# A decoder layer on eight cores: attention interleaved with the dense products, scheduled per engine, with pre-tiled weights and a new start

## What was changed

- A `schedule` pass reorders each engine's operations before they are emitted. It is a list scheduler with a cost for each operation: it looks some operations ahead on each queue and takes the one that can start first. Operations made by `either` (some casts and PSUM copies) have a ScalarE and a VectorE form, and the pass picks the engine.
- The host lays the weights out as 33 blocks of 128 x 4096, and x in blocks of the same kind, so that each load is one contiguous row per partition; the first v' block is in two column halves, and the first pieces of x and of this block come through f32 staging and a cast on VectorE and ScalarE.
- The order of stages is new: v', u with the spatial products, k and v, then q. Attention's 32 steps are interleaved with the second half of q, the gMLP gate and branch, and half of the attention gate and branch. The output product is interleaved with the rest of these and with the up product.
- The mask is added by VectorE in the same instruction that takes the maximum; the v' bias is added by VectorE from a tile that one f32 product spreads over the partitions (before, two products with a row of ones for each half); the copies of k to the other 64 partitions are written by ScalarE (before, DMA).
- Sigmoid becomes a tanh with its factor of 2 carried into the layer norm's epsilon and the residual; a layer norm's scaling and affine part are two VectorE operations; the very last block's sums are cut into column pieces.

The core of the diff:

```diff
+    def schedule(self):
+
+        look = {"pe": 16, "act": 8, "dve": 12, "pool": 6, "sp": 3}
...
+            best = None
+            for e in ENGS:
+                held = False
+                cand = [(pos, o, e) for pos, o in enumerate(left[e][:look[e]])]
+                if e in ("act", "dve"):
+                    f = "dve" if e == "act" else "act"
+                    cand += [(pos, o, f) for pos, o in enumerate(left[f][:look[f]]) if o.alt is not None]
+                for pos, o, home in cand:
+                    if o.dma and held and e == "pool":
+                        continue
+                    held = held or o.dma
+                    at = free[e]
...
+                    if o.table is not None and o.table != table:
+                        at += 1.3
+                    key = (at + 0.06 * pos + (0.05 if home != e else 0.0), pos)
+                    if best is None or key < best[0]:
+                        best = (key, at, e, pos, o, home)
...
+            if home != e:
+                o.eng = e
+                o.fn, o.cost = o.alt
...
+        self.schedule()
...
+    xt_d = din("xt", [2 * NG, 128, 4096])
+    xh_d = din("xh", [NG, 128, 1024])
+    wst_d = din("wst", [NW, 128, 4096])
...
-            stream += [((g, "zv", i), col_chunk(w_in_v, 2560 + i * 512)) for i in range(2)]
...
+            stream += [(g, "zv", 0), (g, "zv", 1), (g, "zu", 0), (g, "zu", 1), (g, "kv", 0), (g, "q", 0), (g, "q", 1)]
+            stream += [(g, "gb", i) for i in range(4)]
+            stream += [(g, "ga", i) for i in range(4)]
+            stream += [(g, "o", 0), (g, "o", 1)]
...
+        stage = [(reg1[:, 0:1024], Buf("stage0")), (reg1[:, 1024:1536], Buf("stage1"))]
+        ld(stage[0][0], xt_d[0][:, 0:1024], [stage[0][1]])
+        ld(stage[1][0], wst_d[0][:, 0:512], [stage[1][1]])
...
+        rowz, ones1 = lnbuf[0:1, 0, :], lnbuf[0:1, 1, 0:128]
...
+        cp(xflat[0][:, 0:1024], stage[0][0], [stage[0][1]], [B_x[0][0]])
+        act(ring[0][:, 0:512], stage[1][0], AF.Copy, [stage[1][1]], [B_ring[0][0]])
+        for kp in range(1, 4):
+            first(xflat[0], xt_d[0], kp, 1024, B_x[0])
+            first(ring[0], wst_d[0], kp, 512, B_ring[0])
+        for kp in range(4, 8):
+            first(ring[0], wst_d[0], kp, 512, B_ring[0])
...
+        def fb(e):
+            e.matmul(ps[:, 6, :], lhsT=ones1, rhs=rowz[:, 0:512], start=True, stop=True)
+            return e.matmul(ps[:, 7, :], lhsT=ones1, rhs=rowz[:, 512:1024], start=True, stop=True)
+        timed(P.op("pe", fb, reads=[B_ln], writes=[B_ps[6], B_ps[7]]), 1.8)
+        cp(bzv, flat2(6), [B_ps[6], B_ps[7]], [B_bzv])
...
-                        e.matmul(o, lhsT=ones_row, rhs=rows[0:1, half * 512:(half + 1) * 512], start=True, stop=False)
-                        e.matmul(o, lhsT=ones_row, rhs=rows[0:1, 1024 + half * 512:1024 + (half + 1) * 512], start=False, stop=False)
...
+                tt(zt, flat2(b2), bzv, ALU.add, [B_ps[b2], B_ps[b2 + 1], B_bzv], bzt)
+                act(zt, zt, AF.Gelu_apprx_tanh, bzt, bzt)
...
+                    for half in range(2):
+                        hk = 2 * c_ + half
+                        pr = slice(half * 64, half * 64 + 64)
+                        po = slice(64 - half * 64, 128 - half * 64)
+                        for i, pd in enumerate((pr, po)):
+                            act(kdT[pd, hk, t0:t0 + n], ps[pr, b, 0:n], AF.Identity, [B_ps[b], C["bcol"]], [B_kd[hk][ip + 3 * i]], bias=bcol[pr, 48 + hk:49 + hk])
...
+            def gate_unit(kind, e_, th):
+                w, bw = w8p((g, kind, e_ // 2), 0)
+                b = bank()
+                mm8(ps[:, b, :], lambda k: w[:, k, (e_ % 2) * 128:(e_ % 2 + 1) * 128], lambda k: xp[th][:, k, :],
+                    bw + B_x[th], [B_ps[b]])
+                tg, btg = h1(9 + rot("tg", 3))
+                c0 = (0 if kind == "ga" else 8) + e_
+                act(tg, ps[:, b, :], AF.Tanh, [B_ps[b], C["hgate"]], btg, bias=hgate[:, c0:c0 + 1], scale=0.5)
...
+            def branch_unit(kind, e_, th):
+                w, bw = w8p((g, kind, e_ // 2), 1)
+                b = bank()
+                src, bs_ = (sgT, B_sg[th]) if kind == "gb" else (attnT, B_at[th])
+                mm8(ps[:, b, :], lambda k: w[:, k, (e_ % 2) * 128:(e_ % 2 + 1) * 128], lambda k: src[:, th, k, :], bw + [bs_], [B_ps[b]])
+                tg, btg = gate.pop((kind, e_, th))
+                if kind == "gb":
+                    stt(mixb[:, th, e_, :], tg, 1.0, ps[:, b, :], ALU.add, ALU.mult, btg + [B_ps[b]], [B_mb[e_][th]])
+                else:
+                    stt(tg, tg, 1.0, ps[:, b, :], ALU.add, ALU.mult, btg + [B_ps[b]], btg)
+                    tt(mixT[:, th, e_, :], tg, mixb[:, th, e_, :], ALU.add, btg + [B_mb[e_][th]], [B_mT[th]])
...
+            units = [(th, hk, b) for th in range(2) for hk in range(4) for b in range(4)]
...
-                            e.matmul(ps[:, b2 + b_, cb * 256:(cb + 1) * 256], lhsT=identb[:], rhs=mask_t[:, 0:256], start=True, stop=False)
...
+                            r = e.matmul(ps[:, b_, cb * 256:(cb + 1) * 256], lhsT=qT[base:base + 64, th, hq // 2, bb * 128:(bb + 1) * 128],
+                                         rhs=kdT[base:base + 64, hk, blk * 128:blk * 128 + 256], start=True, stop=True)
...
-                P.op("dve", lambda e: e.tensor_reduce(out=stt[:, 0:1], in_=Sall, axis=AX.X, op=ALU.max),
...
+                o = P.op("dve", lambda e: e.tensor_tensor_reduce(
+                    out=ms.rearrange("p (j s) -> p j s", j=4), in0=flat2(0).rearrange("p (j s) -> p j s", j=4),
+                    in1=masks[:, mi, :].unsqueeze(1).broadcast_to([128, 4, 256]), scale=1.0, scalar=-3.0e38, op0=ALU.add, op1=ALU.max,
+                    accum_out=mx[:, bb:bb + 1]), reads=[B_ps[0], B_ps[1], C["masks"]], writes=bms + [B_amx[ai]])
+                o.cost = 1.43
+                stt(mx[:, 4 + bb:5 + bb], mx[:, bb:bb + 1], -0.125, negsk4[:, hk:hk + 1], ALU.mult, ALU.min, [B_amx[ai], C["sinks"]], [B_amx[ai]])
...
+                act(p16, ms, AF.Exp, bms + [B_amx[ai]], bpt, bias=mx[:, 4 + bb:5 + bb], scale=0.125)
...
+                either(pts.bitcast(BF16), ps[:, b, :].bitcast(BF16), [B_ps[b]], bpts)
...
+            todo = dense + gas
+            per = len(dense + gas[:6]) / NT
...
+                    att_S(t)
+                nxt = min(int(round((t + 1) * per)), len(todo))
+                part = todo[done:nxt]
+                done = nxt
+                cut = (len(part) + 1) // 2
...
+                if 0 <= t - 2 < NU:
+                    att_T(t - 2)
...
+            def ln_affine(r, br, s, out, bout):
+                t = lst[:, s, :]
+                stt(r, r, t[:, 12:13], lnbuf[:, 0, :], ALU.subtract, ALU.mult, br + [B_st[s], B_ln], br)
+                stt(out, r, t[:, 15:16], lnbuf[:, 1, :], ALU.mult, ALU.add, br + [B_st[s], B_ln], bout)
...
+                        for ip, (c0, n) in enumerate(((0, 512), (512, 256), (768, 256))):
```

More of the change, by code:

```diff
@@ L29 @@
 DFF = 4096
+NEG = -1.0e30
 class Buf:
@@ L92, in alias_after @@
             nb.readers = nb.readers + acc
+    def schedule(self):
+        look = {"pe": 16, "act": 8, "dve": 12, "pool": 6, "sp": 3}
+        seen_after = {"pe": 0.3, "act": 0.2, "dve": 0.15, "pool": 0.2, "sp": 0.2}
+        left = {e: list(self.ops[e]) for e in ENGS}
+        order = {e: [] for e in ENGS}
+        free = {e: 0.0 for e in ENGS}
+        done = {}
+        wire = 0.0
+        table = None
+        while True:
+            best = None
[10 more added lines that the diff above has]
+                    at = free[e]
+                    for d in o.deps:
+                        t = done.get(d)
+                        if t is None:
+                            at = None
+                            break
+                        at = max(at, t if d.dma else t if d.eng == e else t + seen_after[d.eng])
+                    if at is None:
+                        continue
+                    if o.table is not None and o.table != table:
[3 more added lines that the diff above has]
+                        best = (key, at, e, pos, o, home)
+            if best is None:
+                break
+            _, at, e, pos, o, home = best
+            del left[home][pos]
+            if home != e:
+                o.eng = e
+                o.fn, o.cost = o.alt
+            order[e].append(o)
+            if o.table is not None:
+                table = o.table
+            if o.dma:
+                free[e] = at + (0.9 * o.ndma if e == "pool" else 0.45)
+                wire = max(wire, at + 1.0) + o.cost
+                done[o] = max(wire, at + 2.2)
+            else:
+                free[e] = at + o.cost
+                done[o] = free[e]
+        assert not any(left.values())
+        self.ops = order
+        return max(done.values())
@@ L305, in nstat3 @@
[L305 to L315, removed]
@@ L333, in build_program @@
[L333 to L340, removed]
@@ new lines, in build_program @@
```

(214 more changed lines are left out.)

1233 lines of the change are left out of this document (544 added, 689 removed).

## What the kernel has to compute

```
h   = x @ W_in + b_in                 # (4, 4096, 1024) -> q 1024 | k 256 | v 256 | u 1024 | v' 1024 | gate_a 1024 | gate_g 1024
y_a = sliding_window_attention(q, k, v, sinks) @ W_a   # 16 heads of 64, 4 kv heads, window 128, a sink per head
y_g = (gelu(u) * (tril(W_s) @ LN(gelu(v')) + b_s)) @ W_g   # per chunk of 128 tokens, 8 groups
mix = sigmoid(gate_a) * y_a + sigmoid(gate_g) * y_g
x1  = LN(a * x + mix @ W_out)                          # a = 2 ** 0.25
y   = LN(a * x1 + relu(x1 @ W_up)**2 @ W_down)         # 1024 -> 4096 -> 1024
```

## The kernel as it stood

| what | before |
|---|---|
| median of 3 runs | 1307.96 us |
| the runs | 1290.25, 1307.96 and 1406.62 us |
| span of the profiled execution, slowest core | 1276.8 us (its own end-to-end time is not listed apart) |
| spans of the eight cores | 1265.9 to 1276.8 us |
| TensorE busy | 1129.9 us (88%), 6344 products |
| VectorE, ScalarE, GpSimd busy | 581.7, 423.1 and 166.7 us |
| chain that ended last | TensorE 69%, VectorE 15%, DMA 6%, ScalarE 4% |
| mean granted TensorE clock, core 7 | 0.954 |

### Its profile

The page is one execution under the profiler, slowest core; times in us unless marked ns, Lnnn a source line. Parts: engine busy times, 40 slices in busy tenths (PEclk is TensorE's granted clock), DMA queues, the critical chain, the costliest instruction groups (busy, mean ns, idle before and its releaser), DMA issues.

```text
span 1276.8 us, 18351 instructions; the slowest of 8 cores (1265.9 to 1276.8 us)
## 1 busy us (share of the span) xinstructions
PE 1129.9 (88%) x6344; PEld 531.1 (42%) x6344; DVE 581.7 (46%) x965; ACT 423.1 (33%) x542; POOL 166.7 (13%) x348
## 2 busy tenths in 40 slices
PE   1978879999987899999988887999998979999992
PEld 0445533444433344444434454344443434444441
DVE  3038833623236344443651785354232834543356
ACT  0448834321225420131133784442111643003211
POOL 2010002110012010100341000220100201010033
PEclk9989969999999999999989997999999999999997
DMA  9990000856576271494149600073556446229012
GB/s 156 152 190 2 2 1 1 104 67 90 71 119 139 48 113 20 78 156 64 50 112 204 84 2 1 1 84 49 66 83 86 130 66 95 37 52 164 16 50 82
DMA packets 90398, 98.61 MB, mean 77 GB/s; under 512 B 2498, under 2 KB 76610, under 8 KB 89796
## 3 DMA queue, kind: packets, MB, share of 16 engines
q0 software_dynamic: 83328, 73.93, 42.3%
q1 hardware_dynamic: 6980, 23.52, 5.3%
HBM read 161.79 MB, written 8.39 MB: 133 GB/s over the span
## 4 chain that ended last, share of the span: by engine, by line
PE 69%; DVE 15%; DMA 6%; issue 5%; ACT 4%; POOL 1%; SPq 1%; DVEq 1%; POOLq 0%; ACTq 0%
PE ps L937 18%; PE ps L823 17%; PE ps L997 12%; PE ps L513 8%; PE ps L754 5%; DVE stat L629 5%; PE ps L866 2%; DMA y<-scr 2%; DMA xres<-x 1%; DMA regB<-regB 1%; DVE scr L1012 1%; DMA scr<-wsT 1%; PE ps L617 1%; DVE scr L476 1%; DVE scr L474 1%
## 5 line engine op out<-in xcount | busy, mean ns | idle before, releaser
L937 PE MATMUL ps<-regC,ring 128*128 128x512 bf16 x1024 | 225.3, 382 | 18.7 <-ACT regC L916 14.1
L997 PE MATMUL ps<-ring,regA 128*128 128x512 bf16 x1024 | 221.7, 379 | 9.8 <-DVE regA L947 9.8
L946 ACT ACTIVATE scr<-ps 128x512 f32<-128x512 f32 x128 | 76.5, 597 | 266.1 <-PE ps L937 222.1
L937 PEld LDWEIGHTS ps<-regC,ring 128*128 128x128 bf16 x1024 | 100.5, 98 | 141.9 <-issue 24.1
L947 DVE SCALAR_TENSOR_TENSOR regA<-ps,scr 128x512 bf16<-128x512 f32 x128 | 88.5, 692 | 149.4 <-ACT scr L946 145.0
L997 PEld LDWEIGHTS ps<-ring,regA 128*128 128x128 bf16 x1024 | 99.9, 98 | 131.6 <-issue 11.7
L513 PE MATMUL ps<-xT_s,ring 128*128 128x512 bf16 x512 | 121.9, 399 | 4.9 <-ACT regB L548 4.9
L823 PE MATMUL ps<-xT_s,ring 128*128 128x512 bf16 x512 | 115.7, 379 | 0.0
L834 DVE TENSOR_TENSOR scr<-ps,scr 128x512 f32<-128x512 f32 x32 | 22.1, 691 | 147.7 <-ACT scr L831 147.7
L629 DVE TENSOR_REDUCE stat<-ps 128x1 f32<-128x1024 f32 x64 | 77.9, 1216 | 19.3 <-PE ps L622 18.9
L637 ACT ACTIVATE scr<-ps,stat 128x1024 bf16<-128x1024 f32 x64 | 71.2, 1114 | 43.3 <-PE ps L622 21.1
(11 more groups left out here) (103 smaller groups left out, 1159.3 us busy)
## 6 DMA issues: line engine op xcount, KB each, us to landing
ring<-w_up POOLq DMA_DIRECT2D x16, 1024.0 KB, 12.5
ring<-w_down POOLq DMA_DIRECT2D x16, 1024.0 KB, 15.7
ring<-w_in POOLq DMA_DIRECT2D x12, 1024.0 KB, 23.9
ring<-w_in POOLq DMA_DIRECT2D x20, 512.0 KB, 12.8
xres<-x SPq DMA_DIRECT2D x16, 512.0 KB, 6.5
y<-scr SPq DMA_DIRECT2D x16, 512.0 KB, 2.6
ring<-w_bra POOLq DMA_DIRECT2D x8, 512.0 KB, 7.6
ring<-w_brg POOLq DMA_DIRECT2D x8, 512.0 KB, 10.4
```

The lines of the kernel that those rows point to most:

```text
L937: r = e.matmul(ps[:, b, :], lhsT=wv[:, k, (fidx % 4) * 128:(fidx % 4 + 1) * 128], rhs=x1T[:, k, th * 512:(th + 1) * 512], start=(k == 0), ...
L946: P.op("act", lambda e: e.activation(out=sq, in_=ps[:, b, :], func=AF.Square), reads=[B_ps[b]], writes=[bsq])
L997: r = e.matmul(ps[:, b2 + half, :], lhsT=hT[:, fi, blk * 128:(blk + 1) * 128], rhs=wd[fi // 4][:, fi % 4, half * 512:(half + 1) * 512], st ...
```

## A guess before measuring

TensorE was taken to bound the kernel: 1030 us busy plus 67 us idle gives a 1097 us span, and runs lying 13 to 31 us above it give 1110 us, range 1060 to 1165 us.

## On the chip

Faster: a run takes 18.0% less time than it did.

The changed kernel is faster: the ratio of its time to that of before is 0.820, 95% interval 0.813 to 0.828. Its runs took 1051.92, 1053.34, 1213.72 and 1222.31 us (median 1133.53), those of before 1277.58 to 1406.62 us (median 1299.11 over four). In the longer runs of both kernels one die ran at a lower clock, and they are left out of the ratio and of all that follows. The profiled execution took 1053.34 us at a span of 1051.8 us. So the gain is some 225 us of span.

The account below looks back on a forecast made before the run.

Parts of the forecast that it names:

- 67 us of idle time: TensorE idle over the whole span: 22 us at the start, 15 at the end, 30 between; 146.9 us before.
- TensorE's busy time becomes 1030 us: Whole kernel: TensorE's 1129.9 us of busy time less 52.7, 27.2 and 24 us gives 1026, rounded to 1030 us.
- The mask: In attention, TensorE's mask products go since VectorE adds the mask: 52.7 us less busy time.
- The bias: The two bias products on TensorE go: 13.7 + 13.5 = 27.2 us less busy time.
- The clock: Behind attention the granted clock of 0.70 loses about 12 us; keeping it up in both groups saves 24 us.
- With dense products between the steps the clock stays up: In both attention groups, dense products keep TensorE busy and its clock up, worth 24 us.
- Between start and end 30 us of idle time remain: TensorE's idle time at the borders of stages falls from 96.7 us to 30 us.
- The start keeps 22 us, the end 15 us: TensorE idles some 22 us waiting for x and first weights, and 15 us at the end, its last block cut.
- The runs lie 13 to 31 us above the span: Measured runs of before exceed the span by 13 to 31 us, so a 1097 us span becomes 1110 us.
- The other side: VectorE overloaded in 64 interleaved steps, 5.5 us each: 128 us, plus 100 us from clock 0.70, some 1340 us; slower: 0.02.

Follow-up runs that it names:

- run 660: Not a follow-up run: "run" is the verb here, and 660 counts the dense products that run in the two groups' attention stretches of the changed kernel.

## Afterwards

### Why the prediction was right in direction and too slow by 57 us

**The main cause.** TensorE bounded the kernel before and still does; the change put dense products into the time in which attention's chain through the engines leaves TensorE free. With attention by itself again and all else kept, the changed kernel takes 1190.5 us in place of 1052.6 us, 138 us more. With two pairs of PSUM banks for the scores of that attention, as the kernel before has them, it takes 1164.4 us, still 112 us more. Attention itself is no quicker: from the first to the last maximum of a group it takes 111.4 us with dense products in it and 109.4 us without. The maximum's row of the first group after, with its first and last start:

```profile
L874 DVE CUSTOM_DVE_ANT_1 scr<-ps,masks x32: 1212/1224/1225, 113.8 to 225.2; 128x1024 f32<-128x1024 f32 x32
```

In that stretch and the second group's run 660 dense products, counted by their weight loads (in brackets behind the second busy time, PEld), 143 us at 0.2165 us each. (They are the second half of q, the gMLP gate and branch, and of attention's gate and branch only three of the sixteen pairs, not half.) The windows of after, for the dense products' line alone, then for all engines, and those behind the last maximum:

```profile
113.80:225.20 111.40, 73.86 (x312) 29.46 (x326) 1.00 0.32 63
620.60:731.20 110.60, 75.93 (x320) 30.18 (x334) 1.00 0.33 63
...
113.80:225.20 111.40, 106.79 (x960) 57.78 (x975) 79.12 (x206) 75.19 (x88) 4.81 (x13) 1.00 0.32 63
620.60:731.20 110.60, 108.05 (x967) 58.20 (x982) 82.71 (x211) 70.79 (x83) 4.85 (x13) 1.00 0.33 63
...
225.20:236.00 10.80, 10.69 (x91) 5.96 (x91) 8.46 (x22) 4.94 (x8) 0.20 (x1) 1.00 0.27 54
731.20:742.00 10.80, 10.70 (x92) 5.96 (x92) 8.44 (x22) 4.97 (x7) 0.20 (x1) 1.00 0.26 54
```

The dense products are carried for almost nothing (222 us for the two groups with them, 219 us without), and that is the 138 us. The attention of the kernel before was tighter; its windows from the first to the last maximum, from there to the next dense product, and over the three half blocks of v' that follow:

```profile
83.80:159.70 75.90, 63.62 (x752) 37.33 (x750) 63.67 (x150) 60.38 (x66) 6.15 (x31) 0.96 0.18 29
699.70:777.70 78.00, 63.87 (x752) 37.37 (x750) 63.79 (x150) 61.67 (x67) 6.15 (x31) 0.94 0.28 45
...
159.70:172.46 12.76, 6.05 (x73) 5.01 (x73) 5.72 (x19) 5.34 (x7) 0.20 (x1) 0.60 0.01 2
777.70:790.54 12.84, 6.05 (x72) 5.01 (x73) 5.74 (x18) 5.22 (x7) 0.20 (x1) 0.59 0.01 2
172.46:185.92 13.46, 13.46 (x32) 3.48 (x31) 2.29 (x4) 2.31 (x2) 0.00 (x0) 0.50 0.00 0
790.54:803.99 13.45, 13.45 (x32) 3.48 (x31) 2.29 (x4) 2.31 (x2) 0.00 (x0) 0.50 0.00 1
```

Between the maxima it took 153.9 us there and takes 222.0 - 143 = 79 us beside its dense products now, 75 us less. The end of attention, behind the last maximum, took 25.6 us with TensorE half idle and takes 21.6 - 17.3 = 4 us now, as 80 dense products run in it, 21 us less. The six half blocks behind it ran at a clock of 0.50, at 4.49 us each where later ones take 2.37 us, and that is 13 us. So interleaving gives some 109 of the 225 us of span, close to the 112 us above.

The rest is assigned by rows, not by runs. The start gives 15 us and the end 9 us by TensorE's idle time, and the bias products 16 us (worked out below). The waits ahead of the up, output and down products were 37.6 us and are 4.5 us at most; without the schedule pass they and those of the transposes between them are some 13 us, so most of that comes from the order written by hand. That is 182 us in all; some 43 us in small waits are not assigned. The schedule pass, which is part of several of these, is worth 40 us: without it the kernel took 1092.3 us. With neither the pass nor the interleaving it took 1225.0 us, 53 us below the shortest run of before: these 53 us are the other changes together, less what the single pair of banks costs there, and of them only the mask products were tried by themselves.

**The sum, step by step.** The prediction expected 1110 us, 1060 to 1165: 1030 us of busy time, 67 us of idle time, and 13 us above the span.

- *TensorE's busy time becomes 1030 us: 1129.9 us less 52.7 for the mask products, 27.2 for the bias products and 24 for the clock behind attention.* Measured 1013 us. That it came so near is in part luck: the three terms are too large for what they name, and another was left out. The first two are rows' busy times, and a row's busy time isn't what its products add to the time: the rows of the kernel before make 1194 us where TensorE is busy for 1129.9 us.
    - *The mask:* put back alone into the changed kernel, its products cost 37 us. A 256-column product is recorded as 275 ns long, but 256 of them add 145 ns each, because the next product starts before the last one ends. The Trainium skill, "TensorE: Matmul & The Clock Gate", section "Single matmul latency", gives a product's latency at the full clock as (398 + columns) / 2.4 ns, by which, as an estimate, 512 columns last 379 ns and 256 columns 273 ns. The trace agrees, 379 and 273 to 275 ns, while its 512-column products follow one another every 0.2165 us.
    - *The bias:* before, a half block of v' with its two bias products took 2.37 us at the full clock, and its eight other products make 8 x 0.2165 = 1.73 us. That is 20 us for the 32 half blocks, less 4 us for the f32 products in their place: 16 us.
    - *The clock:* 12 us was read from one window's mean clock and doubled; dense products ran at 0.50 in six half blocks only, the 13 us above.
    - *Left out:* attention's other products take less busy time in a full stretch. From the first maximum to the end of attention TensorE was busy for 139.6 us in the two groups before, and for 236.2 us now, of which 740 dense products make 160.2 us: 76 us are left, 64 us less and not 52.7. The scores' row, with no mask products between them, fell from 37.9 to 25.1 us.
- *With dense products between the steps the clock stays up.* Right: 0.954 before, 0.995 after, 1.00 in every window up to the last. That dense work is what holds it is shown by a filler: four useless products in each step of attention by itself, 64 us in all, made that kernel 18 us faster (1172.1 in place of 1190.5 us), at a clock of 0.95 in place of 0.53 in attention. The Trainium skill, "TensorE: Matmul & The Clock Gate", section "Loop structure matters more than you think", says that the loop nest decides whether TensorE's clock stays up, and gives a long DMA wait before every product as the bad case. The trace agrees that the order decides, but it took no DMA wait here: with attention by itself the clock was 0.50 for a window in which TensorE was busy for 27 of 40 us, and its waits there, for VectorE and ScalarE, were 2.5 us at the longest.
- *Between start and end 30 us of idle time remain.* This is the term that was mis-sized most: 12 us, some 6 of them from products missing in the trace. Waits at the borders of stages are nearly gone; the longest between start and end is 0.9 us.
- *The start keeps 22 us, the end 15 us.* Measured 12.3 and 14.2 us. Products begin at 8.5 us, on the first piece of the first block. The bias product, which held the queue for 8.6 us without the schedule pass, was moved behind the first of them; how much of the start each of the two saves was not tried apart.
- *The runs lie 13 to 31 us above the span.* Wrong: 1.5 us after (1053.3 beside 1051.8), and 1.6 us in a run of before that lists its own span (1278.2 beside 1276.6). The 13 to 31 us came from setting one run's time beside another's span.

These terms make 17 + 18 + 10 + 1 + 11 = 57 us. The runs of 1052 and 1053 us lie 7 us below the lower end of the range, 1060 us. The median of the four runs, 1133.5 us, lies inside it by luck, as the middle between 1053 and 1214 us.

**The other side.** The risk that the prediction named was a VectorE that can't follow, with attention's steps at 5.5 us and some 1340 us in all. Steps took 3.6 us, VectorE was busy for 79.1 of 111.4 us there, and TensorE for 106.8. Adding the mask on VectorE was nearly free: the masked maximum over 1024 elements takes 1.22 us and an 0.08 us read of its result, the plain one 1.22 us.

### What to carry to other kernels

When a stage is a chain through all engines and none is full, don't shorten the chain first: look for independent products of later stages and write them between its steps: here they cost almost no time there (222 us for both groups with them, 219 us without), and TensorE's clock stayed up as well. Write that order by hand, and let a scheduler polish it: the order by hand was worth 133 to 138 us here (112 us against an attention with two pairs of banks), the scheduler 34 to 40 us. Price removed products by putting them back alone, not by their row's busy time: the same 256 mask products, with a row of 52.7 us, cost 37 us where dense products fill TensorE, 12 us with attention by itself, and nothing with attention by itself and two pairs of banks, where they lift the clock most.

### What the runs showed of the hardware

- Taking products out of a stage can lower TensorE's clock in it and so save no time. Attention by itself with two pairs of banks ran at a granted clock of 0.59 in both groups without the mask products and at 0.93 and 0.84 with them, in the same time (1164.4 and 1162.8 us). With one pair it ran at 0.54 and 0.52 without them and at 0.65 to 0.70 with them; in the kernel before, with them and an order of its own, at 0.96 and 0.94.
- The loads' packets fell from 90398 to 19524 for the same 98.5 MB, and the landing time of a 1 MB block from 12.5 to 15.7 us (up and down blocks) to 10.2 us. Of TensorE's waits before none names a weight block, and after only the first block is named, so no run here shows what the packets are worth.
